# Down weights of pairs 2 to 14 in 4 MB units, and the embedding projection moved ahead of the down products

**Profiler page.** How to read it: one execution, slowest core, us unless ns; L and a number is a source line. 1 busy time by engine, 2 the same in 40 slices (tenths; PEclk the granted TensorE clock), 3 DMA queues, 4 the chain that set the end, 5 groups by cost and what they waited for, 6 DMA issues and landing times.

```text
span 1176.4 us, 12321 instructions
## 1 busy us (share of the span) xinstructions
PE 1144.4 (97%) x5336; PEld 573.3 (49%) x5336; DVE 276.3 (23%) x735; ACT 112.3 (10%) x238; POOL 1.4 (0%) x8
## 2 busy tenths in 40 slices
PE   9999999999999999989999999999999999999997
PEld 8868886643343443524444344444444444434344
DVE  3124312334212131202121212121212111312124
ACT  1124410200000000000000000000000010000022
POOL 0000000000000000000000000000000000000000
PEclk9999999999999999989999999999999999999999
DMA  9833349599999999999999999999999999999981
GB/s 345 331 143 143 143 178 398 215 383 417 428 427 427 427 427 429 436 430 431 430 432 427 430 431 432 430 432 431 431 431 430 424 426 426 428 428 426 415 335 37
DMA packets 40664, 443.10 MB, mean 377 GB/s; under 512 B 5128, under 2 KB 9888, under 8 KB 19872
## 3 DMA queue, kind: packets, MB, share of 16 engines
q1 hardware_dynamic: 40272, 441.99, 89.6%
q10 hardware_dynamic: 304, 0.28, 0.1%
q0 software_dynamic: 32, 0.01, 0.0%
HBM read 441.22 MB, written 1.05 MB: 376 GB/s over the span
## 4 chain that ended last, share of the span: by engine, by line
PE 76%; DMA 22%; ACT 1%; issue 0%; DVE 0%; SPq 0%; DVEq 0%
PE bank L1612 25%; DMA slot<-in_w_gate_up 14%; PE bank L1317 11%; PE bank L1692 8%; PE bank L1711 7%; PE bank L1544 5%; PE bank L1583 4%; DMA slot<-in_w_down 3%; PE bank L1460 2%; PE bank L1862 2%; DMA down_slot<-in_w_gate_up 2%; DMA down_slot<-in_w_down 2%; PE bank L1552 2%; PE bank L1726 1%; PE bank L1325 1%; ACT gates L693 1%
## 5 line engine op out<-in xcount | busy, mean ns | idle before, releaser
L1612 PE MATMUL bank<-slot,gates 128*64 128x512 f32 x1648 | 428.9, 597 | 10.2 <-DMA slot<-in_w_gate_up 9.2
L1612 PEld LDWEIGHTS bank<-slot,gates 128*64 128x64 f32 x1648 | 141.6, 138 | 243.8 <-issue 241.7
L1612 PE MATMUL bank<-down_slot,gates 128*64 128x512 f32 x384 | 149.2, 600 | 3.7 <-DMA slot<-in_w_gate_up 3.7
L1100 DVE TENSOR_SCALAR xnT<-bank 128x256 f32<-128x256 f32 x64 | 27.2, 425 | 348.5 <-PE bank L1612 348.2
L1692 PE MATMUL bank<-slot,gates 128*64 128x512 f32 x320 | 99.1, 595 | 2.8 <-ACT gates L693 1.0
L1711 PE MATMUL bank<-slot,gates 128*64 128x512 f32 x432 | 99.2, 595 | 2.1 <-ACT gates L693 2.1
L805 ACT ACTIVATE xnT<-xnT 128x256 f32<-128x256 f32 x64 | 26.7, 417 | 772.1 <-DVE xnT L1100 772.1
L1544 PEld LDWEIGHTS bank<-xnT,h 128*128 128x128 f32 x480 | 87.3, 267 | 11.8 <-issue 11.8
L1544 PE MATMUL bank<-xnT,h 128*128 128x128 f32 x480 | 90.0, 346 | 0.0
L1317 PE MATMUL bank<-xnT,slot 128*128 128x256 f32 x384 | 83.5, 379 | 0.0
L1612 PEld LDWEIGHTS bank<-down_slot,gates 128*64 128x64 f32 x384 | 46.3, 138 | 65.0 <-issue 64.8
(11 more groups left out here) (236 smaller groups left out, 759.2 us busy)
## 6 DMA issues: line engine op xcount, KB each, us to landing
slot<-in_w_gate_up SPq DMA_DIRECT2D x26, 4096.0 KB, 28.2
slot<-in_w_gate_up SPq DMA_DIRECT2D x42, 2048.0 KB, 24.1
slot<-in_w_down SPq DMA_DIRECT2D x25, 2048.0 KB, 26.2
slot<-in_w_down SPq DMA_DIRECT2D x10, 4096.0 KB, 24.3
down_slot<-in_w_gate_up SPq DMA_DIRECT2D x12, 2048.0 KB, 29.6
down_slot<-in_w_gate_up SPq DMA_DIRECT2D x6, 4096.0 KB, 26.8
slot<-in_w_gate_up SPq DMA_DIRECT2D x18, 1024.0 KB, 12.3
down_slot<-in_w_down SPq DMA_DIRECT2D x4, 4096.0 KB, 27.7
```

What stands on the lines that cost most here:

```text
L1100: v.tensor_scalar(glu[b], psum[:, 0:CHUNK:2], LIMIT, None, ALU.min).then_inc(clip_sem, 1)
L1612: last = mm(bank[4 + n][c, :], xg[:, r * m + j, c], w[:, CHUNK * n:CHUNK * (n + 1)], start=False, stop=(m == steps - 1 and j == r - 1), sk ...
```

**Timings so far.**

- median time: 1178.19 us
- profiled execution: its own time: 1178.2 us
- profiled execution: its span: 1176.4 us
- TensorE busy: 1144.4 us, 97% of the span
- granted TensorE clock, mean: 0.994 of full speed
- VectorE, ScalarE busy: 276.3 us, 112.3 us
- DMA moved: 443.10 MB, mean 377 GB/s
- the chain that ended last: 76% TensorE, 22% DMA
- TensorE waits on DMA of gate-up weights between 270 and 1130 us: 13.9 us in 10 waits
- TensorE waits on DMA of down weights in the same stretch: 2.7 us in 3 waits

**Reference program.**

```python
def moe_block(hn, w_router, b_router, w_gate_up, b_gate_up, w_down, b_down):
    ...
    def expert_block(args):
        xb, e = args
        gu = xb @ w_gate_up[e] + b_gate_up[e]          # 1024 -> 2048
        glu = jnp.minimum(gu[:, ::2], SWIGLU_LIMIT)
        lin = jnp.clip(gu[:, 1::2], -SWIGLU_LIMIT, SWIGLU_LIMIT)
        act = glu * jax.nn.sigmoid(SWIGLU_ALPHA * glu) * (lin + 1.0)
        return act @ w_down[e] + b_down[e]             # 1024 -> 1024
    ...

def reference(...):
    ...
        ple_gate = jax.nn.sigmoid(rms_norm(h, ple_norm[i]) @ w_ple_gate[i])
        h = h + ple_gate * (p[i] @ w_ple_proj[i])
    return rms_norm(h, final_norm)
```

**Modification.** Down is wide in pairs 2 to 14 instead of 5 to 11. The projection's unit is followed by an empty place, so that it takes two places and the wide units after it start at an even tile. In pair 12 the transposes of `p` and the four projection products come between the transposes of the activations and down, instead of in and behind down; the copies of their results are moved to match. One tile that only the jobs after the pairs use is `slot[0]` instead of `slot[2]`.

```diff
 def wide(p, kind="gu"):
-    return WIDE_FROM <= p <= PROJ_PAIR if kind == "gu" else WIDE_FROM <= p < PROJ_PAIR
+    return WIDE_FROM <= p <= PROJ_PAIR if kind == "gu" else 2 <= p < PAIRS - 1
...
     if _p == PROJ_PAIR:
-        STREAM.append(("proj", _p, 0, 0))
+        STREAM += [("proj", _p, 0, 0), None]
...
-        job_gu = halves(slot[2]) + halves(slot[3])
+        job_gu = halves(slot[0]) + halves(slot[3])
...
             # VectorE, pair(p)
+                if p == PROJ_PAIR:
+                    for n in (2, 3):
+                        dve.wait_ge(proj_done, n - 1)
+                        v.tensor_copy(proj[:, 1, 512 * (n - 2):512 * (n - 1)], bank[4 + n][:, :]).then_inc(proj_dve, 1)
                 dve.wait_ge(ct_done, p + 1)
...
             # TensorE
-                if p == PROJ_PAIR + 1:
-                    pe.wait_ge(proj_dve, 2)
...
                 if p < PAIRS - 1:
                     act_transposes(p, 0)
                     act_transposes(p, 1)
+                    if p == PROJ_PAIR:
+                        p_transposes()
+                        pe.wait_ge(ld_tail["ple_proj"], 16)
+                        pe.wait_ge(pT_saved, 1)
+                        for n in (2, 3, 0, 1):
+                            if n == 1:
+                                pe.wait_ge(at_saved, 2 * p + 2)
+                            projection(n)
+                        pe.wait_ge(proj_act, 2)
+                        pe.wait_ge(proj_dve, 2)
...
                 elif wide(p, "dn"):
                     down_wide(p)
                 else:
                     down_pair(p)
-                if p == PROJ_PAIR:
-                    ...
-                    for n in range(4):
-                        if n >= 2:
-                            pe.wait_ge(y_saved, DN * p + n - 1)
-                        projection(n)
-                    pe.wait_ge(proj_act, 2)
```

More of the change, by code:

```diff
@@ L820, in _ @@
                     for n in range(2):
-                        actE.wait_ge(proj_done, n + 1)
+                        actE.wait_ge(proj_done, n + 3)
                         copy(proj[:, 0, 512 * n:512 * (n + 1)], bank[4 + n][:, :]).then_inc(proj_act, 1)
@@ L1150, in pair @@
                     v.tensor_copy(Y[:, CHUNK * n:CHUNK * (n + 1)], bank[6 + n][:, :]).then_inc(y_saved, 1)
-                if p == PROJ_PAIR:
-                    for n in (2, 3):
-                        dve.wait_ge(proj_done, n + 1)
-                        v.tensor_copy(proj[:, 1, 512 * (n - 2):512 * (n - 1)], bank[4 + n][:, :]).then_inc(proj_dve, 1)
                 if 0 < p < PAIRS - 1:
@@ L1668, in p_transposes @@
                 pe.wait_ge(ld_tail["p"], 16)
+                pe.wait_ge(at_saved, 2 * PROJ_PAIR + 1)
                 for k in range(2):
@@ L1705, in down_pair @@
                         comb_transpose(bank[5], ct_done)
-                        if p == PROJ_PAIR:
-                            p_transposes()
                     order = [(j, n) for n in range(DN) for j in range(4)] if q and p else [(j, n) for j in range(4) for n in range(DN)]
```

**Forecast.** The prediction took weight loads to set the pace from 270 us on, with the DMA engines never idle. It summed 1178.2 + 5.2 (later tail) + 0.5 (slow clock) = 1183.9 us, range 1181 to 1187.

**Effect.** Slower: a run takes 0.64% more time than it did.

The kernel after takes 1186.15 us (median of 5 runs, 1185.9 to 1187.6) against 1178.19 us before (5 runs, 1177.95 to 1178.54): ratio 1.0064, 95% interval 1.0052 to 1.0076, slower by 8.0 us. The profiled execution has a span of 1184.0 us against 1176.4.

What follows compares the result with a forecast made beforehand.

Steps and rivals of the forecast that it cites:

- Down of pair 14 starts when the full 8.4 MB have landed: Pair 14: both halves of down wait for all 8.4 MB, so down starts at about 1072.8 instead of 1066.2 us.
- the gap of 0.49 us: Pair 14 before the change: TensorE's wait ahead of down's second half, at about 1073.7 us, taken as down's weights completing.
- Nothing behind it takes the delay back: Pair 15's last gate-up step: reached at about 1113.7 instead of 1108.39 us, data waiting; the whole tail moves by 5.2 us.
- The clock was the mis-sized term: Pair 14: an idle time of 6 us may lower the clock for a moment, 0 to 2 us, taken as 0.5.
- The better rate of longer runs: Down loads of pairs 2 to 4 and 12 to 14: 431 against 427 GB/s, gaining about 1.1 us.
- The ring stays ahead: Around pair 12: the ring of loads stays ahead despite the empty place; no cost in time given.
- TensorE's set-back in pair 12: Pair 12: the empty place and moved projection put TensorE 1 to 2 us back, which it makes up.

**Why the prediction was right, and where a term was off.**

The kernel became 8.0 us slower (1178.19 to 1186.15 us, ratio 1.0064, interval 1.0052 to 1.0076), because in pair 14, the last pair before the tail, TensorE may no longer start down on the first 4.2 MB of weights but waits for all 8.4 MB. That idle time of 6.04 us moves the rest of the kernel, and it also drops TensorE's clock. With pair 14 alone put back to 2 MB units the kernel took 1178.97 us (ratio to before 0.9998); with pair 14 wide and pairs 2 to 4, 12 and 13 narrow it took 1187.29 us. The forecast was 1183.9 us, within 1181 to 1187: the measured time lies about 2.2 us above it, nearly all of it from the clock.

- **Down of pair 14 starts when the full 8.4 MB have landed.** Forecast: 1072.8 us. It started at 1072.61, right behind the landing of the last unit at 1072.52. This held. What released TensorE from the gap of 0.49 us in the kernel before, from which part of this was inferred, no trace names. That the forecast fits within 0.2 us is partly luck: the unchanged kernel, measured again, started at 1074.42, after a clock of 0.50 at 230 us had held its loads back by 1.6 us.
- **Nothing behind it takes the delay back.** In the kernel before, TensorE came to pair 15's last gate-up step only 0.50 us ahead of its load, and no load stood in the chain after that. Forecast: 5.2 us later there. Measured, the first scatter products inside that step came 7.8 us later. The mechanism held, the 2.6 us more are the next point; without them it is 5.2. The agreement to the tenth is luck: the forecast's own terms give a start of gate-up 6.1 us later and, less the 0.50 us, 5.6 us at the end, and it was rounded on the way to 5.2. That wait turned out to be worth 0.8 us.
- **The clock was the mis-sized term.** I took 0.5 us, of 0 to 2, for the slow clock after an idle time of 6 us; it cost 2.6 us, outside these bounds. After the idle time the granted clock was 0.50, the level of 1.2 GHz, in the window 1073 to 1078 us, and the first half of down took 9.74 us instead of 7.1: 2.6 us. With six spare matmuls in the same gap, down started at 1072.70, the clock stayed at 1.00, the half took 7.09 us and the kernel 1183.69 us against 1187.56 us unchanged beside it (by the two profiles 1.7 us of this difference come from a drop of the clock at 230 us in the unchanged kernel's execution, and 2.3 us from the spare work). So the loss is about 5.2 us of waiting and 2.6 us of slow clock. I sized the term by a small case in the kernel before (15.27 us for a step of 13.9 after a wait of 2.98 us) and overlooked a full one there: after a wait of 3.71 us at 502.85 the matmuls lasted 1.06 us instead of 0.59 for 5.1 us, at a granted clock of 0.51, a price of 2.5 us. The kernel after has a second full one in pair 4, 9.99 us for a half after a wait of 4.64 us. The Trainium skill, page "TensorE: Matmul & The Clock Gate", section "What's actually happening", tells of a gate that halves the clock by how busy the engine has been, and that activity releases. By that rule, work without use in the gap keeps the clock up, and the trace with the spare matmuls agrees (1.00 instead of 0.50).
- **The better rate of longer runs, 1.1 us, is not seen in the time.** With pair 14 narrow and pairs 2 to 13 wide the kernel took 1178.97 us, with only pairs 5 to 11 wide 1178.49 us, and the intervals against the kernel before (0.9988 to 1.0007 and 0.9991 to 1.0011) cover each other. Executions of one kernel scatter by 2 us, more than the term, so whether part of it is there stays open. The traces have hints both ways: 429 GB/s in 340 to 400 us with wide down and 427 before, and weights of pair 14 that landed 1.0 us later (1073.49 instead of 1072.52) where pairs 2 to 4, 12 and 13 were narrow; but with pairs 2 to 13 wide the last gate-up load landed no earlier than before (1110.19 against 1108.35, in an execution that was 1.5 us late from 230 us on). The Trainium skill, page "DMA: Bandwidth & Descriptors", section "Where 436 GB/s comes from", puts the ceiling of one core's ports at 435 GB/s; an estimate by that figure leaves at most 2% above the 427. The trace agrees: 431 was the most in 100 us here, and 436 in 30 us (470 to 500 in the kernel before). The same section of the Trainium skill lets the HBM side, about 358 GB/s for each core, bind loads from HBM; the 427 to 431 measured here are above that, and the measurement decides.
- **"The ring stays ahead" missed, without a price in the time.** The empty place makes the four places of pair 12's down wait for gate-up of the same pair, so their first load is issued at 930.45 us instead of 908.93. The DMA share in 925 to 940 us is 0.94 at 387 GB/s, where it was 0.99 at 414 before: 27 GB/s over 15 us are 0.41 MB, or 0.9 us at 430 GB/s. In the three kernels that kept the empty place and changed which pairs are wide, it was 0.93 to 0.95. But with the empty place and the moved projection alone, at 390 GB/s in this stretch, the last gate-up load of pair 15 landed at 1108.33 us, against 1108.35 before, and the time was the same (1178.49 us, ratio 1.0001). So these 0.9 us did not reach the end there, and they can't be called the reason for the missing gain.
- **TensorE's set-back in pair 12, forecast as 1 to 2 us, is made up.** In that same kernel, down of pair 13 came 2.1 us later and down of pair 14 at 1066.23 us as before (1066.22). This held, with a set-back slightly larger than forecast.

**What to carry to other kernels.**

Where two engines run side by side, a coarser unit makes the consumer wait for one more unit's landing. In the middle of the stream that was made up at the next wait for a load (pairs 2 to 13 here: 1178.97 us, ratio 0.9998); at the last place where loads still pace the work nearly all of it reaches the end (down 6.4 us later, the end 5.2 us without the clock). So don't make the last units coarser, and look for the last load in the chain before choosing where to stop; finer ones than 2 MB were not tried. Price an idle time of TensorE of some microseconds with the slow clock behind it, by the dearest case in the trace at hand: here 6.04 us of waiting brought 2.6 us on top, and the trace before had a case of 2.5 us.

**What the runs showed of the hardware that was not expected.**

- The granted clock after an idle time falls on some waits and not on others. Full: after 1.93 us (pair 13, next half 7.09 us), 2.11 us (gate-up of pair 14 before), and 2.75 us (pair 3 of the kernel after, measured again, next half 7.09 us). Lower: after 2.39 us (pair 3) the next half took 8.64 us, after 2.83 us 8.78 us (pair 3 with the 13 spare matmuls later on), after 4.64 us 9.99 us, after 6.04 us 9.74 us, after 7.78 us 9.23 us. The cost does not grow with the wait, and the length of the wait alone does not say whether it comes.
- The clock can fall without such a wait. In two of the eight profiled executions here it read 0.50 in 230 to 232 us, behind the router's small products, where TensorE's longest wait was 1.15 us, and 1.00 in the other six. It comes at a bad place: the next loads are issued 1.1 to 1.7 us later than in those six, and the DMA moves 4 GB/s in 236 to 238 us. In one of the two, the kernel after measured again, the wait in pair 14 then ends 1.7 us later than in the run with 6 spare matmuls.
- A float32 matmul with 128 stationary columns and 512 moving ones took 0.86 us in two records (11.16 us for 13), about as long as four of the 64-column records of the expert products (32 in 7.09 us, 0.89 us for four, two at a time): the products of two experts side by side on the two halves of the columns cost about as much as one full-width product.
